# Prompt attention spread over the query tile, its norm in the last stage, and scores in pieces of one key tile

**Profiler page.** How to read it: one execution, slowest core, us unless ns; L and a number is a source line. 1 busy time by engine, 2 the same in 40 slices (tenths; PEclk the granted TensorE clock), 3 DMA queues, 4 the chain that set the end, 5 groups by cost and what they waited for, 6 DMA issues and landing times. The chain is left out here.

```text
span 4620.4 us, 63809 instructions
## 1 busy us (share of the span) xinstructions
PE 4098.4 (89%) x24680; PEld 3459.9 (75%) x24680; DVE 1125.0 (24%) x2876; ACT 796.2 (17%) x1535; POOL 223.9 (5%) x274
## 2 busy tenths in 40 slices
PE   8999995445888888882689999999999999999999
PEld 7888884444566666661678888888888888888888
DVE  4334430103655554540011001110011100111001
ACT  1000000002555555550010000100001000010000
POOL 0010000000111101000000000000000000000000
PEclk9999996676999999995599999999999999999999
DMA  4101008664100110002133222232222322222221
GB/s 154 44 13 46 29 23 260 188 192 113 22 15 15 15 15 9 8 4 65 45 128 114 74 77 82 92 114 73 78 79 95 111 76 78 78 96 73 78 78 64
DMA packets 214297, 348.19 MB, mean 75 GB/s; under 512 B 41535, under 2 KB 141688, under 8 KB 212865
## 3 DMA queue, kind: packets, MB, share of 16 engines
q1 hardware_dynamic: 162480, 292.80, 20.3%
q10 hardware_dynamic: 50697, 43.79, 3.1%
q0 software_dynamic: 864, 7.85, 0.5%
HBM read 312.54 MB, written 36.56 MB: 76 GB/s over the span
## 5 line engine op out<-in xcount | busy, mean ns | idle before, releaser
L1598 PE MATMUL ps_t<-h_gained,w_ring 128*128 128x257 f32 x5120 | 1111.2, 379 | 0.0
L1598 PEld LDWEIGHTS ps_t<-h_gained,w_ring 128*128 128x128 f32 x5120 | 966.0, 189 | 143.8
L1574 PE MATMUL ps_t<-ff,w_ring 128*128 128x257 f32 x4096 | 888.5, 379 | 0.0
L1574 PEld LDWEIGHTS ps_t<-ff,w_ring 128*128 128x128 f32 x4096 | 772.8, 189 | 115.1
L319 PE MATMUL ps_z<-x_gained,w_in_sb 128*128 128x257 f32 x2816 | 619.5, 380 | 21.2 <-DVE x_gained L355 21.2
L319 PEld LDWEIGHTS ps_z<-x_gained,w_in_sb 128*128 128x128 f32 x2816 | 532.3, 189 | 102.8 <-issue 22.2
L970 ACT ACTIVATE PT_pr<-ps_p 128x384 f32<-128x384 f32 (+4 forms) x576 | 260.6, 495 | 309.7 <-PE ps_p L906 268.0
L906 PE MATMUL ps_p<-ident,S_pr 128*128 128x128 f32 x1648 | 261.4, 294 | 38.0 <-DVE var_pr L1128 21.9
L1717 DVE SCALAR_TENSOR_TENSOR ff<-ps_t,rstd_h 128x514 f32<-128x514 f32 x128 | 88.8, 694 | 781.4 <-PE ps_t L1598 781.4
L906 PEld LDWEIGHTS ps_p<-ident,S_pr 128*128 128x128 f32 x1648 | 184.5, 147 | 112.1 <-issue 53.9
L569 PE MATMUL ps_cmp<-pages,w_cmp_sb 128*64 128x128 f32 x2048 | 149.2, 320 | 130.1 <-DMA pages<-in_cache_cmp 130.1
(11 more groups left out here) (256 smaller groups left out, 2591.3 us busy)
## 6 DMA issues: line engine op xcount, KB each, us to landing
w_ring<-in_w_tail SPq DMA_DIRECT2D x328, 512.0 KB, 3.5
pages<-in_cache_cmp SPq DMA_DIRECT2D x256, 128.0 KB, 3.6
pages<-in_cache_cmp ACTq DMA_DIRECT2D x256, 128.0 KB, 3.9
w_in_sb<-in_w_in SPq DMA_DIRECT2D x22, 512.0 KB, 13.8
x_chunk<-in_xT SPq DMA_DIRECT2D x16, 514.0 KB, 6.9
mix_chunk<-scratch_mixT SPq DMA_DIRECT2D x4, 2056.0 KB
x_chunk_t<-in_xT SPq DMA_DIRECT2D x4, 2056.0 KB
out_yT<-h SPq DMA_DIRECT2D x32, 257.0 KB
```

Of the source, the lines that this page charges most:

```text
L1574: mm = pe.matmul(zp[zi][:, hh, 0:HF], w[:, i], src[:, k, hh * HF:(hh + 1) * HF], start=(first and i == 0), stop=(final and i == len(ks) - ...
L1598: mm = pe.matmul(zp[m % 3][:, hh, 0:HF], w[:, k], a[:, k, hh * HF:(hh + 1) * HF], start=(k == 0), stop=(k == KT - 1), skip_group_check=True)
```

**Starting point.**

| what | value |
|---|---|
| time, median of three runs | 4624.23 us (4618.73 to 4624.44) |
| the profiled execution | 4622.4 us |
| its span, first to last instruction | 4620.4 us |
| mean granted TensorE clock | 0.930 |
| PE busy | 4098.4 us, 89% of the span |
| VectorE busy | 1125.0 us, 24% |
| ScalarE busy | 796.2 us, 17% |
| POOL busy | 223.9 us, 5% |

**Computes.**

```python
a = rmsnorm(h); z = a @ w_in
# group A: 8 heads of 64, 2 key/value heads; three branches with their own keys and values
o_c, p = softmax(q @ k_cmp.T * SCALE + bias) @ v_cmp         # compressed blocks of 32 keys
idx    = top8(sum of p over the 4 heads of a group and 2 blocks)   # blocks of 64 keys
o_s    = softmax over the selected blocks;  o_w = softmax over a window of 512 keys
o_att  = gates[0] * o_c + gates[1] * o_s + gates[2] * o_w
mix    = concat(rmsnorm(o_att, out_norm[:512]), rmsnorm(y_conv, out_norm[512:]))
h = h + mix @ w_out
h = h + relu(rmsnorm(h) @ w_up)**2 @ w_down
h = h + sigmoid(rmsnorm(h) @ w_ple_gate) * (p_i @ w_ple_proj)
```

**Patch.**

1. **The order of the prompt's items.** Per tile it is now win 0, win 1, cmp of the next tile, win 2, win 3, sel 0 to 3. The look-ahead of two items counts windows and selected items only; the scores of cmp of tile q+2 are made at the end of sel 3 of tile q. `choose` is split into `rank` and `choose`, and VectorE's blocks (`cmp_probs`, `output`, `rank`, `cmp_output`, `choose`) each get a place of their own behind one item. `coef_sel` of q-1 stands behind win 0, `coef_win` behind sel 0.
2. **Output banks.** The windows have one bank, compressed and selected share the other. `o_att` has three buffers and is stored as it is.
3. **The norm.** The turns `var` and `rms` and their steps on POOL and VectorE go, as do the norm of the sample tokens (five VectorE steps, one matmul, one root, two loads). In `tail`, for each chunk, ScalarE squares the four attention rows of `mix_chunk`, POOL adds, PE sums over features with `sums(0)`, ScalarE and VectorE make the inverse root, and VectorE multiplies the four rows in place by it and the gain. PE begins with the conv half (k = 4 to 7) of the first three `w_out` units, `sums(0)` after the first, and makes their attention half when the four rows are ready.
4. **Scores** are made one key tile at a time.

The core of the diff:

```diff
-    items = [x for q in range(NT) for x in [("cmp", q, 0)] + [("win", q, r) for r in range(4)] + [("sel", q, r) for r in range(4)]]
+    items = [("cmp", 0, 0)]
+    for q in range(NT):
+        items += [("win", q, 0), ("win", q, 1)] + [("cmp", q + 1, 0)] * (q + 1 < NT) + [("win", q, 2), ("win", q, 3)]
+        items += [("sel", q, r) for r in range(4)]
...
+        if kind == "sel" and r == 3 and q + 2 < NT:
+            scored[-1] = scored[-1] + of_item[at["cmp", q + 2, 0]]
         extra = []
-        if kind == "win" and r == 1 and q:
-            extra = [("var", q - 1)]
-        if kind == "win" and r == 3:
-            extra = ([("rms", q - 1)] if q else []) + [("coef_win", q)]
-        if kind == "sel" and r == 3:
+        if kind == "win" and r == 0 and q:
+            extra = [("coef_sel", q - 1)]
+        if kind == "sel" and r == 0:
+            extra = [("coef_win", q)]
+        if kind == "sel" and r == 3 and q == NT - 1:
             extra = [("coef_sel", q)]
...
-                    for a in range(0, 128 * n, 256):
-                        w = min(256, 128 * n - a)
+                    for y in range(n):
                         for g in range(2):
-                            mm = pe.matmul(sbank(u, g)[:, a:a + w], qt[half(g), r], keys[half(g), 128 * k0 + a:128 * k0 + a + w],
-                                           start=True, stop=True)
+                            mm = pe.matmul(sbank(u, g)[:, 128 * y:128 * y + 128], qt[half(g), r],
+                                           keys[half(g), 128 * (k0 + y):128 * (k0 + y) + 128], start=True, stop=True)
...
+                    if kind == "win" and r == 0:
+                        if not q:
+                            cmp_output(0)
+                        if more:
+                            cmp_probs(q + 1)
+                    if kind == "win" and r == 1 and q:
+                        output(q - 1, 1)
+                    if kind == "win" and r == 2 and more:
+                        rank(q + 1)
+                    if kind == "win" and r == 3:
+                        coefficients(q, 0)
+                        if more:
+                            cmp_output(q + 1)
+                    if kind == "sel" and r == 1:
+                        output(q, 0)
+                    if kind == "sel" and r == 2 and more:
+                        choose(q + 1)
+                    if kind == "sel" and r == 3:
+                        coefficients(q, 1)
...
                     pe.wait_ge(s_in, ONE + 32 * c + 32)
-                    for m in range(KT):
+                    pe.wait_ge(s_gt, ONE + KT * c)
+                    for m in range(3):
+                        w = unit_at(m)
+                        tile(m, mx, range(4, KT), w[:, 4:KT], final=False)
+                        if m == 0:
+                            sums(0)
+                    pe.wait_ge(s_an, ONE + 4 * c + 4)
+                    for m in range(3):
+                        used(tile(m, mx, range(4), unit(), first=False))
+                    for m in range(3, KT):
...
+                    dve.wait_ge(s_in, ONE + 32 * c + 32)
+                    norm(0)
+                    for k in range(4):
+                        own.post(dve.scalar_tensor_tensor(mx[:, k], mx[:, k], ga[:, k:k + 1], rs[:], ALU.mult, ALU.mult), s_an, 4)
+                    own.settle(s_an, 4)
```

More of the change, by code:

```diff
@@ L675, in _ @@
                     sp.dma_start(t[n][:], d["kvT"][KVROW[n], :, 0:SEQ]).then_inc(s_k, 16)
[L676 to L682, removed]
+                sp.dma_start(t["score_band"][:], d["score_band"]).then_inc(s_k, 16)
+                sp.wait_ge(s_k, 16 * 3)
             @block.tensor
@@ L761, in prompt @@
     turn_of = {x: k for k, x in enumerate(turns)}
+    scoring = {u: n for n, u in enumerate(first + [u for us in scored for u in us])}
+    assert len(scoring) == len(units)
     soft = {i: n for n, i in enumerate(i for i, x in enumerate(items) if x[0] != "cmp")}
+    soft_items = list(soft)
     item_at = {x: i for i, x in enumerate(items)}
     last_unit = lambda kind, q, r: of_item[item_at[kind, q, r]][-1]
-    order_of = {"cmp": 0, "win": 1, "sel": 2}
+    turn_no = {x[1]: n for n, x in enumerate(x for x in turns if x[0] == "unit")}
+    other = [("cmp", 0)] + [x for q in range(NT) for x in [("cmp", q + 1)] * (q + 1 < NT) + [("sel", q)]]
+    other_at = {x: n for n, x in enumerate(other)}
     bc = lambda a, n: a.rearrange("p (h o) -> p h o", o=1).to_broadcast([128, a.shape[1], n])
@@ L791, in upto @@
                 eng.wait_ge(s, n)
-        sbank = lambda u, g: sp_[(2 * u + g) % 3]
+        sbank = lambda u, g: sp_[(2 * scoring[u] + g) % 3]
         tbank = lambda k, g: tp_[(side0[k] + g) % 3]
-        obank = lambda kind, q: O[(3 * q + order_of[kind]) % 2]
         slot = lambda i: soft[i] % 3
[L798 to L810, removed]
         copies, n = [], 0
@@ L814, in prompt, with bank_free @@
             copies.append(n)
-            n += {"unit": 2, "coef_win": 1, "coef_sel": 1}.get(what, 0)
+            n += 2 if what == "unit" else 1
+        def bank_free(eng, k, g):
+            upto(eng, s_cp, copies[k] + g - 2)
         with nc.Block() as block:
@@ L908, in turn @@
                         mm.then_inc(s_t, 1)
-                for u in of_item[0] + of_item[1]:
+                for u in first:
                     scores(u)
@@ L1060, in fetch @@
                             return
-                        first = cm[:, :, 0:2 * len(mine) - 1:2]
+                        even = cm[:, :, 0:2 * len(mine) - 1:2]
                         if wide[-1] % 2:
@@ L1064, in fetch @@
                                                    cm[:, :, wide[-1]:wide[-1] + 1], ALU.max))
[L1065 removed]
+                        own(dve.tensor_reduce(t["nmax"][:, slot(i)], even, X, ALU.max, negate=True), s_mx, 1)
                 def cmp_probs(q):
@@ L1139, in _ @@
[L1139 to L1140 removed]
+                for u in first:
                     fetch(u)
                 cmp_probs(0)
+                rank(0)
                 choose(0)
                 for k, (what, x) in enumerate(turns):
[L1145 to L1166 removed]
@@ new lines, in _ @@
+                    if what != "unit":
+                        continue
+                    i = units[x][0]
+                    kind, q, r = items[i]
+                    more = q + 1 < NT
+                    for u in scored[k]:
+                        fetch(u)
+                    if x != of_item[i][-1]:
+                        continue
+                    if kind == "win" and r == 0:
+                        if not q:
+                            cmp_output(0)
+                        if more:
+                            cmp_probs(q + 1)
```

307 lines of the change are left out of this document (130 added, 177 removed).

**Forecast.** PE was taken as the limit, in the attention losing time to waits and half clock. From 4622.4 us, -91 - 44 - 20 - 8 + 36 - 3 - 3 + 16 = -117 gave 4505; forecast alone 4475 to 4540, with rivals 4455 to 4580.

**After the run.** Change in run time: -2.6%.

The changed kernel takes 4498.78 us (median of four runs, 4498.2 to 4502.35) against 4621.49 us of the kernel before (median of four): a ratio of 0.9736, 95% interval 0.9719 to 0.9753. Its profiled execution took 4498.41 us (span 4496.6), 124.0 less than the 4622.4 of the kernel before. The forecast was 117 less.

A forecast was written before the change was run, and what follows sets the result against it.

The forecast's parts named there:

- the double wait at the boundary: Between query tiles, PE waits 1.41 us for compressed probabilities, then 2.93 for window scores; granted clock 0.50 for ten us behind.
- (b): Prompt attention, 1239 to 2077 us: clock stays up once the long double wait at twelve boundaries goes; -44 us.
- (d): Score units: pieces of 128 columns instead of 256, each with its own weight load; -8 us, bounds -12 and +176.
- (e): Attention: new PE waits from compressed scores behind window scores and VectorE's displaced blocks; +36 us, bounds 0 and +70.
- (g): Last stage: the norm made there four times, once a chunk, adds PE waits and work; +16 us, bounds +6 and +31.
- (a): Attention: PE's waits on the norm's variance and last step, compressed probabilities and window scores go; -91 us.
- (c): Attention: PE's sixteen variance turns and root transposes go, 1.0 + 0.25 us a tile; -20 us.
- (f): Attention's end and sample stage: norm steps before the last store go, also a sample-stage chain and two loads; -3 us each.
- the share of 0.15 us for the change of form: Score-piece estimate: fixed time per unit beside 0.109 us a step, derived from the timing of values of two and four tiles.
- the 1.5 us a tile for the three blocks: Attention: PE wait per tile from VectorE's probabilities, output and ranking, each now standing singly before a fetch; 1.5 us.
- The rival with hidden waits: Attention: the new PE waits are all hidden behind PE's two steps between scores, adding 0; 4469 us, chance 0.14.
- the slower one: Every score unit: weight loads of the small pieces aren't hidden, up to +184 us against the forecast's -8; 4689, chance 0.05.

**Why the prediction came out right.**

The time was forecast at 4505 us and is 4498.8, within the forecast's own range. The mechanism, the double wait at the boundary and the clock behind it, was right; that the number is so close is partly luck, since (b), (d), (e) and (g) were off and cancelled in part. The forecast's own range was drawn narrower than its reason: the bounds of (e) and (g) added up give 4459 to 4554, not 4475 to 4540.

(a) Waits gone, -91: right. The groups it names are gone, or down to the first two tiles; the kernel with the norm alone moved shows that 34.8 us of idle time belong to the norm (29.6 forecast; POOL's two small waits, 3.8, had been left out), the rest to the new order with its output banks.

(b) Clock, -44: the cause was right, the size 6 short. All twelve falls went, and they go with the order and its banks (44.1 us; from tile 4 on 47.1, all that was lost there). The other 5.9 came when the norm left, and were not forecast; 5.3 of them lie ahead of tile 4, where the clock differs by as much between kernels with the same code, so they are not shown to be the norm's.

(c) PE work of the norm, -20: -23.0 measured.

(d) Pieces, -8: the sign was wrong. The step that failed is the share of 0.15 us for the change of form, which was taken from the values. Start to start, a unit of two, three, four tiles takes 0.646, 0.869, 1.092 us: 0.112 a step, as the compressed scores showed, and 0.2 for the rest. With pieces of two tiles the same units take 0.634, 0.854, 1.065. Over 60, 120 and 84 units that is +4.8 us; the runs show +4.1 from tile 4 on.

(e) New waits, +36: half of it. The compressed scores behind other scores cost 11.0 us for 13.5 forecast. VectorE's blocks, forecast at 1.5 us a tile, cost at most the 6.7 us of the window scores, under 0.5 a tile. The step that was mis-sized is the 1.5 us a tile for the three blocks: VectorE stands idle 0.7 us or more between most window fetches of tile 11, and PE has two steps to do, so a single block of 2.65 us leaves a wait of 0.22, where five us in one place leave 2.53.

(f) Ends, -3 for the sample stage: -2.7. The attention's end cannot be told apart from (a).

(g) Norm in the last stage, +16: +21.9. The wait before the sum, forecast at 3.4, is 3.23, and the work is 4.4 us for 3.6. The 0.5 before the attention halves isn't there. What was mis-sized is the clock: it stood in the upper bound only, and it fell at all three waits, 7.2 us. The same trace had shown in the earlier trace rows that a wait of 2.93 is followed by half clock, so it belonged in the term.

Against the two tables, 19 us more of idle time went than forecast, nearly all of it the 18 too much in (e), and 6 more of the clock's loss; the work fell by 12 less and the last stage grew by 6 more. That leaves 7, the 124 us measured against 117. The rival with hidden waits (4469) was right on VectorE's blocks and wrong on the compressed scores; the slower one had the sign of (d) right and its size wrong by far.

Three things stay open. PE still waits 21.4 us for the selected scores, where a turn is followed by two units; nothing was tried there. Of the 79 us that the new order, banks and pieces bring, stacking the blocks takes 35 back and the pieces cost 4; how the rest divides between the compressed turn's place and the separate banks is not shown. And the first tiles lose 10 to 20 us to the clock, differently from kernel to kernel, and no run tells why.

**What to carry to other kernels.**

On an engine that works in order, spread the helper's blocks so that one stands ahead of each transfer that the limiting engine waits for: here 2.65 us alone cost 0.22, and five us in one place 2.53. Price a long wait of TensorE (2.5 us and more here) with the clock behind it, which here came to between about half and all of the idle time again: 42 us of idle time and 44 us of clock went together, and with the blocks in one place 25 and 11 came back. The 11.0 us of 0.8 us waits that went with the compressed scores elsewhere had no such share. When a chain has to end before a stage can go on, an earlier start helps and a later wait doesn't.

**What the hardware showed that was not expected.**

- Waits of 2.93 us, each 1.7 us of work behind one of 1.4 to 1.6, brought half clock at all twelve boundaries, both before and with the norm alone moved; waits of 2.53 us without such a one ahead at five of eleven; waits of up to 1.2 us from tile 5 on never in the changed kernel. In the last stage waits of 3.2 us brought it at all three chunks of the changed kernel and at two of three with pieces of two tiles, waits of 3.5 us with the later sum at three of four. The same wait can thus cost its own length alone, or, with 3.4 to 6.8 us at half clock, half of that more (an estimate: PE was busy in these stretches).
- It is not one wait's length alone. In the kernel before with pieces of one key tile, waits of 0.88 and 1.17 us stand 2 us apart in tile 12, with half clock behind them (order in time of PE, then busy time):

```profile
1769.42 0.94 PE L865 MATMUL ps_s<-ks_pr,q_pr 64*128 64x128 f32 x12 [0.88 <-DVE chunk_max_pr L1042]
1771.53 1.44 PE L905 MATMUL ps_p<-ident,S_pr 128*128 128x128 f32 x6 [1.17 <-DVE var_pr L1127]
```
```profile
1771.70:1775.10 3.40, 3.40 (x24) 2.74 (x25) 0.00 (x0) 1.79 (x4) 0.41 (x1) 0.50 0.02 5
```

In the kernel before, waits of 0.89 and 1.17 us stand at the same place, and the clock stays full. What decides between the two is open.

- A score matmul of 128 columns takes 0.112 us a step where one of 256 takes 0.216, start to start with both halves, though each has a weight load of its own: the second load costs 0.008 us.
- From tile 4 on, three kernels with the same attention agree within 0.04 us over 730; their first tiles differ by 5 us.
